# Adaptive norms in two token halves across the boundary of producer and consumer

**Profile.** The page is one execution under the profiler, slowest core; times in us unless marked ns, Lnnn a source line. Parts: engine busy times, 40 slices in busy tenths (PEclk is TensorE's granted clock), DMA queues, the critical chain, the costliest instruction groups (busy, mean ns, idle before and its releaser), DMA issues. The chain is left out here.

```text
span 3437.4 us, 43582 instructions
## 1 busy us (share of the span) xinstructions
PE 3220.2 (94%) x16752; PEld 2534.5 (74%) x16752; DVE 1686.9 (49%) x2853; ACT 1194.9 (35%) x1541; POOL 1315.3 (38%) x719
## 2 busy tenths in 40 slices
PE   7998999989988899998988998999999997989998
PEld 6864788877768688886873377888899783378887
DVE  5534342426685573744937526634355737431111
ACT  3254322224744322223234433222344324442222
POOL 3314444444451434342315542343401414544443
PEclk9999999999999899999999999999999998999999
DMA  7510344432101243441100022444454210022321
GB/s 273 207 42 37 114 169 144 188 120 84 64 13 40 94 172 129 173 151 61 62 26 1 1 86 104 162 155 170 144 176 165 86 38 1 25 86 83 108 86 67
DMA packets 54648, 352.99 MB, mean 103 GB/s; under 512 B 5856, under 2 KB 6880, under 8 KB 19552
## 3 DMA queue, kind: packets, MB, share of 16 engines
q1 hardware_dynamic: 54208, 348.79, 27.6%
q10 hardware_dynamic: 288, 2.10, 0.2%
HBM read 348.77 MB, written 2.10 MB: 102 GB/s over the span
## 5 line engine op out<-in xcount | busy, mean ns | idle before, releaser
L393 POOL TENSOR_TENSOR W_LO<-ring,W_HI 128x2048 fp32r<-128x2048 f32 (+1 forms) x177 | 729.2, 4120 | 1049.2 <-ACT W_HI L381 1049.2
L449 PE MATMUL PS<-H_HI,W_HI 128*128 128x512 f32 (+1 forms) x1888 | 712.1, 377 | 30.9 <-DVE H_LO L872 24.3
L451 PE MATMUL PS<-H_HI,W_LO 128*128 128x512 f32 (+1 forms) x1888 | 702.7, 372 | 0.0
L450 PE MATMUL PS<-H_LO,W_HI 128*128 128x512 f32 (+1 forms) x1888 | 702.3, 372 | 0.0
L381 ACT ACTIVATE W_HI<-ring 128x2048 fp32r<-128x2048 f32 (+1 forms) x214 | 366.2, 1711 | 458.7 <-PE PS L439 417.8
L449 PEld LDWEIGHTS PS<-H_HI,W_HI 128*128 128x128 f32 x1888 | 359.2, 190 | 94.8 <-issue 33.5
L451 PEld LDWEIGHTS PS<-H_HI,W_LO 128*128 128x128 f32 x1888 | 358.7, 190 | 62.9
L450 PEld LDWEIGHTS PS<-H_LO,W_HI 128*128 128x128 f32 x1888 | 359.3, 190 | 59.2 <-issue 0.2
L914 DVE SCALAR_TENSOR_TENSOR PS<-ring,SC,PS 128x256 f32<-128x256 f32 x774 | 379.2, 490 | 27.2
L437 PE MATMUL PS<-HID_HI,W_HI 128*128 128x512 f32 (+1 forms) x880 | 325.3, 370 | 4.9 <-DVE W_LO L393 4.0
L439 PE MATMUL PS<-HID_HI,W_LO 128*128 128x512 f32 (+1 forms) x880 | 323.7, 368 | 0.0
(11 more groups left out here) (407 smaller groups left out, 5395.1 us busy)
## 6 DMA issues: line engine op xcount, KB each, us to landing
ring<-w_tiles SPq DMA_DIRECT2D x271, 1024.0 KB, 4.8
ring<-d_tiles SPq DMA_DIRECT2D x80, 704.0 KB, 4.1
X<-xT SPq DMA_DIRECT2D x1, 2048.0 KB, 16.2
WORK<-rope_tables ACTq DMA_DIRECT2D x2, 1024.0 KB, 4.8
outT<-H SPq DMA_DIRECT2D x8, 256.0 KB, 2.2
X<-ctxT SPq DMA_DIRECT2D x1, 1024.0 KB, 8.8
CN<-consts SPq DMA_DIRECT2D x1, 931.0 KB, 7.5
PR<-params SPq DMA_DIRECT2D x1, 465.5 KB, 3.3
```

The source lines that it names most:

```text
L393: eng.tensor_tensor(W_LO[:, b, 0:w], ring[:, g % SLOTS, 0:w], W_HI[:, b, 0:w].bitcast(F32), ALU.subtract).then_inc(sig("tile_split"), 1)
L449: pe.matmul(to, hi[:, cols(k, j)], x_hi(k), start=k == 0, stop=False)
L450: pe.matmul(to, hi[:, cols(k, j)], x_lo(k), start=False, stop=False)
L451: mm = pe.matmul(to, lo[:, cols(k, j)], x_hi(k), start=False, stop=k == n - 1)
```

**Timings so far.**

| | value |
|---|---|
| median of 3 runs | 3442.36 us (3440.98 to 3443.94) |
| span of the profiled execution | 3437.4 us |
| TensorE busy | 3220.2 us, 94% |
| VectorE, ScalarE, GpSimd busy | 1686.9 us (49%), 1194.9 us (35%), 1315.3 us (38%) |
| TensorE's granted clock, 387 to 389 and 389 to 391 us | 0.50, 0.50 |
| same, 391 to 393 and 393 to 395 us | 0.58, 1.00 |
| last down product starts | 3424.86 us |
| the eight output operations (L1110) | 5.39 us from 3429.31 us |

**Reference program.**

```python
def rmsnorm(x, g):
    xf = x.astype(jnp.float32)
    y = xf * lax.rsqrt(jnp.mean(xf * xf, axis=-1, keepdims=True) + EPS)
    return (y * g.astype(jnp.float32)).astype(x.dtype)

for layer in range(DEPTH):
    mod = (cond @ ada_w[layer] + ada_b[layer])[:, None, :]
    shift_m, scale_m, gate_m, shift_f, scale_f, gate_f = jnp.split(mod, 6, axis=-1)
    h = rmsnorm(x, norm_mix_g[layer]) * (1.0 + scale_m) + shift_m
    mixed = ...                      # attention (layer 0), gated linear attention "gdn" (layer 1), hybrid mixer (2, 3)
    x = x + gate_m * mixed
    h = rmsnorm(x, norm_ffn_g[layer]) * (1.0 + scale_f) + shift_f
    x = x + gate_f * swiglu(h, ffn_w_in[layer], ffn_w_out[layer])
return rmsnorm(x, final_norm_g)
```

**Patch.** At five norms (`up000`, `gdn_in`, `up100`, `up300` and the last, `out`) the last tile of the producer is computed for the first 256 tokens and then for the second 256. The addition, squares, sum, `NORM_RSTD` and the chunks follow by half. The first tile of the consumer is computed by halves, too, in the order half, chunk, feature column. The sum of the second half is a product inside the consumer's first half; the sum of the first half is one inside the producer's second half. The output goes out in halves. The rounding of the second up tile is done in four pieces between the chunks. The one `ada` tile after the down tiles becomes `last_up...`, inside the first down tile.

```diff
-                    if layer < 3:
-                        plan.append((f"after_{down}", "w", 1, 0, 1, None))
+                    if layer < 3:
+                        plan.append((f"last_{up}", "w", 1, 0, 1, None))
...
+        IN_HALVES_NORM = {"up000": 2, "gdn_in": 1, "up100": 2, "up300": 2, "out": 1}
...
+        def pe_first_pair(pe, o, hi, lo, normed, between, ends, lag=(0, 0), second=None):
+            for h in range(2):
+                for s in range(DC + lag[h]):
+                    for j in range(2):
+                        k = s - lag[h] * j
...
+                        if j == 0:
+                            normed(h * DC + k)
...
+                        pe.matmul(to, hi(j, k), x_hi, start=k == 0, stop=False)
+                        pe.matmul(to, hi(j, k), x_lo, start=False, stop=False)
+                        mm = pe.matmul(to, lo(j, k), x_hi, start=False, stop=k == DC - 1)
...
+                    if h == 0 and s == 1:
+                        between()
...
+                if m == OWN[name] - 1 and in_halves_norm(NEXT[name]):
+                    pe.wait_ge(sig("tile_split"), SPLIT[name] + m + 1)
+                    for h in range(2):
+                        for j in range(2):
+                            for k in range(DC):
+                                to = PS[:, out_part(j, h):out_part(j, h) + HALF]
+                                pe.matmul(to, hi[:, col(k, j)], O_HI[:, k, columns(h)], start=k == 0, stop=False)
+                                pe.matmul(to, hi[:, col(k, j)], O_LO[:, k, columns(h)], start=False, stop=False)
+                                mm = pe.matmul(to, lo[:, col(k, j)], O_HI[:, k, columns(h)], start=False, stop=k == DC - 1)
+                                if h and j == 0 and k == 3:
+                                    pe_norm_sum(pe, NEXT[name], OUT_SUM, T, 0)
...
+            for j in range(2):
+                act.wait_ge(sig("part_added"), b_p + j + 1)
+                act_square(act, norm, 6 + j, 0, T)
+            act_rstd(act, norm, OUT_SUM, 0, T, chain, 0)
+            act_part(act, 0, 0, shift)
+            act_part(act, 0, 1, shift)
+            act.wait_ge(sig("out_first_added"), b + OWN[name])
+            act_square(act, norm, 8, 0, T)
+            for k in range(2, 5):
+                act_part(act, 0, k, shift)
+            act.wait_ge(evac_done, E0[name] + OWN[name])
+            act_square(act, norm, 9, 0, T)
+            act_part(act, 0, 5, shift)
+            act_part(act, 0, 6, shift)
+            act_rstd(act, norm, OUT_SUM, 0, T, chain, 1)
+            act_part(act, 0, 7, shift)
+            for k in range(DC):
+                if k < PIECES:
+                    round_second(act, norm, k)
+                act_part(act, 1, k, shift)
...
-            pool_add(pool, DC - 2, width)
...
+            pool_add(pool, NEXT[name], DC - 2, width)
+            if in_halves_norm(NEXT[name]):
+                pool_add(pool, NEXT[name], DC, width)
...
+            add(0, 0)
+            add(1, 0)
+            dve_norm_parts(dve, NEXT[name], gain, shift, {2: lambda: add(0, 1), 5: lambda: add(1, 1)})
+
+        def dve_norm_parts(dve, norm, gain, shift, between):
+            for h in range(2):
+                dve.wait_ge(sig("norm_rstd"), RSTD_NO[norm] - 1 + h)
+                for s in range(DC + 1):
+                    if s < DC:
+                        dve_part_scaled(dve, h, s, gain)
+                    if h == 0 and s + 1 in between:
+                        between[s + 1]()
+                    if s:
+                        dve_part_rest(dve, h, s - 1, shift)
...
+                if norm and in_halves_norm(norm) and isinstance(m, int) and m == DC - 1:
+                    for h in range(2):
...
+                            if h and k == 3:
+                                pe_norm_sum(pe, norm, PART_SUM, T, 0)
+                        mm.then_inc(tile_done if h else sig("part_done"), 1)
+                    return
...
-            if after in G0:
-                pe_ada_tile(pe, layer + 1, 2 * UP + 1, 1, False)
...
+                if k == UP - 1 and last in G0:
+                    pe_ada_tile(pe, layer + 1, int(name[-1]) * (UP + 1) + UP, 1, not closes(name))
...
+        def dve_out_norm(dve, add_second):
+            for h in range(2):
+                dve.wait_ge(sig("norm_rstd"), RSTD_NO["out"] - 1 + h)
+                for k in range(DC):
+                    if h == 0 and k == 5:
+                        add_second()
+                    dve.scalar_tensor_tensor(out=H[:, k, columns(h)], in0=X[:, k, columns(h)], scalar=FIN_G[1][:, k, 0:1],
+                                             in1=NORM_RSTD[:, columns(h)], op0=ALU.mult, op1=ALU.mult).then_inc(sig("out_normed"), 1)
...
+            for h in range(2):
+                for k in range(0, DC, 2):
+                    sp.wait_ge(sig("out_normed"), h * DC + k + 2)
+                    sp.dma_start(outT[:, k:k + 2, columns(h)], H[:, k:k + 2, columns(h)]).then_inc(stored, 16)
```

More of the change, by code:

```diff
@@ L377, in round_tile @@
             act.wait_ge(tile_loaded[g % SLOTS], (i + g // SLOTS + 1) * 16)
+            if isinstance(m, int) and m == 1:
+                if name.startswith("up") and side(name):
+                    used = G0[name]
+                elif f"last_up{name[4:]}" in G0:
+                    used = G0[name] - 1
             act.wait_ge(tile_done, used if used else i * SLOTS + (g - 2 * apart + 1))
@@ L394, in rest_tile, with over_own @@
                               ALU.subtract).then_inc(sig("tile_split"), 1)
-        def over_own(eng, name, body, between=None, chain=None, steps=0):
+        def over_own(eng, name, body, between=None, chain=None, steps=0, first=0):
             pairs = side(name)
@@ L402, in over_own @@
             apart = SLOTS // per
-            rounds = (n - 1) // per
-            base = chain.n if chain else 0
+            rounds = (n - 1 - first) // per
             def step(m, v, i):
@@ L409, in step @@
                 body(m, v * apart, i)
+            for m in range(first):
+                step(m, m, 0)
+            base = chain.n if chain else 0
             if rounds:
@@ L509, in pe_out @@
                     mm.then_inc(tile_done if j else sig("out_first_done"), 1)
-            pe_norm_sum(pe, OUT_SUM, sum(w for _, w in segs))
+            pe_norm_sum(pe, NEXT[name], OUT_SUM, sum(w for _, w in segs))
         OUT_SUM = 3072
@@ L547, in act_out, with round_second @@
                     squares(m - 1)
-            squares(OWN[name] - 1)
-            act_rstd(act, OUT_SUM, 0, width, chain)
+            if not in_halves_norm(norm):
+                squares(OWN[name] - 1)
+                act_rstd(act, norm, OUT_SUM, 0, width, chain)
+                return
+            b_p = base("act", "part_added", 2)
+            for j in range(2):
[18 more added lines that the diff above has]
+                act_part(act, 1, k, shift)
+            act.activation(SM[:, 45:46], SM[:, 1:2], ACT.Silu)
+        def round_second(act, name, n):
+            u = 2 if side(name) else 1
+            g, b = G0[name] + u, (SPLIT[name] + 1) % 2
+            if n == 0:
+                act.wait_ge(tile_loaded[g % SLOTS], (g // SLOTS + 1) * 16)
+                act.wait_ge(tile_done, G0[name])
+            c = slice(n * TILE // PIECES, (n + 1) * TILE // PIECES)
+            ins = act.activation(W_HI[:, b, c], ring[:, g % SLOTS, c], ACT.Copy)
+            if n == PIECES - 1:
+                ins.then_inc(sig("tile_rounded"), 1)
         PIECES = 4
@@ L596, in dve_out @@
             b = base("dve", "out_first_done", OWN[name])
-            for m in range(OWN[name]):
+            for m in range(OWN[name] - halves):
                 for j in range(2):
@@ L658, in body @@
                 next_own(dve, name, rest_tile, m, u, i)
+                if "last_" + name in G0 and isinstance(m, int) and m == UP - 1:
+                    dve_ada_tile(dve, layer + 1, "last_" + name, int(name[-1]) * (UP + 1) + UP, 0, 0, 1, chain, apart=3)
                 dve.wait_ge(sig("gate_silu"), m + (b + 1))
@@ L676, in wait_hidden, with wait_first @@
                     pe.wait_ge(sig("hidden_split"), b_h + (UP if k else UP - 1))
+            last = "last_up" + name[4:]
+            norm = CLOSED.get(name)
+            def wait_first(k):
+                if k == UP - 1 and last in G0:
+                    pe_ada_tile(pe, layer + 1, int(name[-1]) * (UP + 1) + UP, 1, not closes(name))
+                wait_hidden(k)
             def product(m, u, i):
@@ L748, in act_down @@
             c0, width = closing_columns(layer, name)
+            norm = CLOSED[name]
+            halves = in_halves_norm(norm)
             act.preload_act_table_set("natural_log_exp_and_others")
@@ L756, in act_down @@
                     act.wait_ge(evac_done, E0[name] + m)
-                    act_square(act, m - 1, c0, width)
+                    act_square(act, norm, m - 1, c0, width)
                     if m < DC:
```

(103 more changed lines are left out.)

230 lines of the change are left out of this document (159 added, 71 removed).

**Estimate beforehand.** TensorE, busy for 94% of the span, was taken as the bound. Savings of 11 us at the up boundaries, some 8 at the projection and 2.5 at the output, together 21 us, gave 3421 us, between 3409 and 3434.

**Outcome.** The edit cost 0.93% of the run time.

The changed kernel took 3474.02 us (median of 4 runs, 3473.26 to 3476.18) against 3441.85 us before (4 runs, 3440.98 to 3443.94): ratio 1.0093, 95% interval 1.0081 to 1.0105. It is 32 us slower. The stretch from layer 2's last HIDDEN (gate times up) to layer 3's first addition to X, which no edit touches, took between 387.3 and 393.9 us in the eight traces. So small differences are read from intervals within the traces.

A forecast was written before the change was run, and what follows sets the result against it.

The forecast's parts named there:

- The weight tile of the modulation only changes place: Modulation weight tile moved into the down product: claimed only to change place, with no time of its own in the sum.
- The first up tile ends near 397.3 instead of 400.9, three times, 11 us saved: Three up boundaries in halves: first up tile ends 3.6 us earlier each time, 11 us in all.
- TensorE's stand: Up boundaries: TensorE asks for the first half's sum near 376 and stands about 4 us, as GpSimd's additions run late.
- the way to the other side: Up boundaries: half clock and VectorE's doubled operations lose 3 us each, kernel 3446 us; slower had chance 0.03.
- A 256-column product starts every 0.12 us: TensorE's cut products: 0.12 us against 0.23 for 512 columns; about 400 cut, adding 5 us in all.
- The projection: Ahead of the linear attention's projection, GpSimd is free, so the pair in halves should end some 8 us earlier.
- The output: End of the program: eight output operations of 0.75 us become half under the products, saving 2.5 us.

**Why the prediction was wrong.**

The forecast was 3421 us (3409 to 3434), faster; it is 3474 us. The main cause is the modulation tile that was moved: with it put back in layers 1 and 2 the kernel took 3453.7 us, so it cost 20.3 of the 32 us. The halves at the three up boundaries (the norms ahead of the up tiles of layers 0, 1 and 3) cost another 18.8 us (to 3434.9 us with these norms whole as well), and the halves at the linear attention's projection and at the output gave back 7.0 us (3441.9 to 3434.9). These are differences of medians, and the ten runs behind 3434.9 us fell in two groups, around 3430 and 3440 us. The traces say about 21 (three steps longer by 7.1 us), 15 (the three boundaries) and -5.5 us (4.1 at the projection, 1.4 at the output) for the same parts. So the first two are firm, and the third is a gain of uncertain size.

**"The weight tile of the modulation only changes place": the main cause of the slowdown, and the step that failed most.** The forecast put the move at nothing, without a reason. But VectorE makes the tile, by sixteen operations of about 0.5 us at three of the six places. In its old place, during the down tiles, VectorE was idle most of the time (it waited 386.0 us for down products in the page before, L789). In the new place, in front of the last product of gate and up, it lies on the path of the whole down stage. The step from the last but one product of gate and up to the last took 18.87 us instead of 11.74, three times; the three places with eight operations cost nothing. Behind it ScalarE rounds the second down tile's weights and GpSimd makes their rest, so TensorE's waits for a weight rest grew from 4.3 to 14.6 us, and fell to 4.4 us with the tile put back. They look like GpSimd's, but they are this cause. Reading VectorE's order of work in the diff, and the 0.49 us of one operation, would have given it.

**"The first up tile ends near 397.3 instead of 400.9, three times, 11 us saved": wrong in sign.** The forecast saw that GpSimd's additions come late, since it first makes the rest of the next weight tile, and took 4 us for TensorE's stand; it was 3.4 us in layer 0 and 3.1 us in layer 3. What it missed is that the late sum removes most of the head start: the first half's reciprocal root came only 1.3 us earlier in layer 0, and 2.5 us in layers 1 and 3, than the whole one had. Layer 0's first product of gate and up came 6.3 us later, not 3.6 us earlier (38.6 against 32.3 us from the start of the third output tile's second addition). It also missed the second subtraction of GpSimd. Put between the chunks, it stopped VectorE for 4.61 us in the middle of the second half, and TensorE stood 4.1 us for that and was granted 0.57 from 405 to 410 us. With the rounding that starts it put behind the chunks the kernel gained only 3.3 us, as the second up tile then waited for it, 1.1 us in layer 0 and 5.2 us in layer 3. With GpSimd nearly relieved of both subtractions, the loss against whole norms fell from 14.2 to 1.3 us by the medians, and by the intervals at the three boundaries from a loss of 13.1 us to a gain of 4.2 us. So GpSimd's load around the boundary is the larger cause of that loss. That GpSimd can hold VectorE up was in the trace before the change: at the projection, beside two subtractions of GpSimd, three VectorE operations took 4.17 us and one H_LO 2.83 us, where at the first up tile they took 2.08 and 0.75 us.

**The clock.** The forecast named the half clock after the new stand, and VectorE's doubled operations, as the way to the other side, with 3 us lost at each up boundary and 3446 us in all. (Its own terms give 3441 us, as the projection and the output would still have gained 10.5 us.) The sign was right for the boundaries: they lost 6.7, 9.4 and 1.8 us by the traces. It had too small a chance, and it left out the modulation tile and GpSimd's hold on VectorE. The granted clock was 0.62 from 385 to 390 us, behind the stand for the sum. What the clock costs apart from the stands was not isolated. An estimate from layer 0's rows: 20 products from 384.31 us and 25 from 403.86 us started about 0.22 us apart where such products elsewhere start 0.12 us apart, some 4.6 us more. Before the change 13 whole-width ones from 387.17 us took 2.7 us more than at full clock. So some 2 of the 6.7 us lost there are the clock's.

**VectorE.** A pair of half-width operations takes 0.79 us where a whole-width one of each kind takes 1.33, so a whole norm costs 10.6 us of VectorE and one in halves 12.7, beside the additions. Where VectorE has a modulation tile to make next, TensorE waited for that: 6.0 us in layer 1 in the changed kernel, against 2.7 before. With GpSimd nearly free it still waited 3.1 us in layer 0 and 7.3 us in layer 1 in halves, and 0 and 2.8 us with whole norms. This fits that halves gained 3.8 us in layer 3, which has no such tile, but nothing in layer 1, once GpSimd was free; no run took the tile away alone.

**What held.** A 256-column product starts every 0.12 us, so cutting costs almost nothing on TensorE. The projection gained where 8 us were forecast, since GpSimd has no weight tile to make in front of that sum. It was 6.0 us at the copy of the first result (from the start of the last but one down tile's addition, 34.0 to 28.1 us), but only 4.1 us from the second result on (44.9 to 40.8 us), as TensorE then waited 1.5 us for the rest of the second weight tile. The output gained 1.4 us against 2.5 (from the start of the last but one addition to the end, 19.6 to 18.1 us). Together that is 5.5 us; the 7.0 us of the medians are no better known than the two groups of runs allow. So the mechanism held at both places, and both terms were sized too high.

**What to carry to other kernels.**

Cutting a norm in halves pays where the engines that make the sum and the operand have little else to do (here the projection and the output, 4.1 and 1.4 us), and not where one of them already has work in that stretch; write down every engine's queue across the boundary, not only the chain. A piece of work that is "moved" has to be priced on each engine that makes it, by what stands behind it in that engine's order: 16 operations of 0.5 us in front of one that a whole stage needs cost 7 us each time. A wait that the profile puts down to one engine can come from another one further up, here a weight rest of GpSimd from an operation of VectorE. Of this change, the halves at the projection and the output are worth keeping, with the modulation tile of the later layers left behind the down tiles: 3434.9 us (ten runs, 3428.4 to 3440.4 us) against 3441.9 us before.

**What the runs showed of the hardware.**

A VectorE operation with two SBUF operands took nearly as long as the GpSimd subtraction that had started just ahead of it: 4.61 us instead of 0.48 us, at each of the three up boundaries. That went away when the subtraction started after VectorE's chunks. VectorE's operations with an operand in PSUM kept their 0.48 us beside the same kind of subtraction. Beside a GpSimd subtraction of 2.36 us at the projection, an H_LO of 256 columns took 2.21 us.

Nearly freeing GpSimd at six weight tiles made the median of the kernel with whole norms 7.0 us lower, but its three boundaries gained only 1.0, 0.0 and 2.2 us. The rest is the scatter of the runs, which fall in two groups some 10 us apart with either (3426.0 to 3429.1 and 3436.3 to 3438.7 us; with the full subtractions 3428.4 to 3430.8 and 3439.0 to 3440.4 us), and more of the first kernel's lie in the lower group. Between the two profiled runs, one of each group, 5.3 us of the difference lie between layer 2's last HIDDEN and layer 3's first addition, where the kernels are the same. The mean granted clock goes with the group: in the kernel with the full subtractions it is 0.973 to 0.975 in the lower one and 0.971 to 0.972 in the upper. What makes a run fall in one group or the other stays open.
